# A hybrid decoder layer on eight cores: the FFN's token halves as two column groups of 289, and a halo of four tokens

### What does this kernel compute?

```python
x = x + gate1 * rmsnorm(merged @ w_out, g_post1)
h = rmsnorm(x, g_pre2) * (1.0 + scale2) + shift2
up = h @ w_ffn_up                                                 # (B, T, 2*D_FF)
upc, new_ffn_buf = causal_dwconv(ffn_buf, up, w_ffn_conv, b_ffn_conv)   # width 3
gt, val = jnp.split(upc, 2, axis=-1)
f = jax.nn.gelu(gt, approximate=True) * val
x = x + gate2 * rmsnorm(f @ w_ffn_down, g_post2)
```

### What was edited?

The halo becomes 4 tokens, so the main run has 1,156 columns and both halves 578. Each half is cut into two groups of 289 columns, and each group gets a bank of its own, from the bank's start. A half's columns are thus not contiguous in PSUM any more: where an eviction takes all 578, it reads a view of two stretches of 289 (`half_ps`); where half B's 450 prompt columns are taken alone, the eviction becomes two (`half_parts`: 289 and 161 columns). The stretch for the sample tokens starts in the second bank. The preceding run of the LRU has 1,020 columns.

```diff
-HALO = 3
+HALO = 4
-NA = 577
+SB_ = 578
+NA = SB_
 NB = N - NA
-SB_ = 578
+HG = SB_ // 2
...
     def job(self, b, nb, groups, parts):
-                t = self.MM(self.ap_ps(b, c1 - c0, c0 - base), lhsT, rhs_fn(c0, c1), idx == 0, idx == n - 1, d, fin)
+                t = self.MM(self.ap_ps(b + gi, c1 - c0), lhsT, rhs_fn(c0, c1), idx == 0, idx == n - 1, d, fin)
+    def half_ps(self, b):
+        return self.psf[:, b * 512:(b + 2) * 512].rearrange("p (g n) -> p g n", g=2)[:, :, 0:HG]
+    def half_sb(self, ap):
+        return ap[:, 0:SB_].rearrange("p (g n) -> p g n", g=2)
+    def half_parts(self, b, a1):
+        return [(self.ap_ps(b + g, min(a1, (g + 1) * HG) - g * HG), g * HG, min(a1, (g + 1) * HG))
+                for g in range(2) if a1 > g * HG]
     def rsqrt(self, r, b, nb, n, after):
-        t = self.A(r, self.ap_ps(b, n), AF.Ln, scale=1.0 / D, bias=EPS, after=after)
+        src, dst = (self.half_ps(b), self.half_sb(r)) if n == SB_ else (self.ap_ps(b, n), r)
+        t = self.A(dst, src, AF.Ln, scale=1.0 / D, bias=EPS, after=after)
...
-            "A": dict(c0=0, n=NA, npr=NA, groups=[(0, 512), (512, NA)], o=self.f32v(O_OA, 16, SB_),
+            "A": dict(c0=0, n=NA, npr=NA, groups=[(0, HG), (HG, NA)], o=self.f32v(O_OA, 16, SB_),
-            "B": dict(c0=NA, n=NB, npr=NPR - NA, groups=[(0, 512), (512, NB)], o=self.f32v(O_OB, 16, SB_),
+            "B": dict(c0=NA, n=NB, npr=NPR - NA, groups=[(0, HG), (HG, NB)], o=self.f32v(O_OB, 16, SB_),
...
         def gated(dst, H, b, m, ch, scale, after, free):
-            sq = sq_chunk(self.ap_ps(b, n), n, after, scale=scale)
-            tp = self.A(dst[:, ch, 0:npr], self.ap_ps(b, npr), AF.Copy, scale=self.mod[:, m, ch, 0:1],
-                        after=[after, self.t_mod[m]] + free)
+            sq = sq_chunk(self.half_ps(b), n, after, scale=scale)
+            g = self.mod[:, m, ch, 0:1]
+            if npr == n:
+                tp = self.A(self.half_sb(dst[:, ch, :]), self.half_ps(b), AF.Copy, scale=g,
+                            after=[after, self.t_mod[m]] + free)
+            else:
+                for src, a0, a1 in self.half_parts(b, npr):
+                    tp = self.A(dst[:, ch, a0:a1], src, AF.Copy, scale=g, after=[after, self.t_mod[m]] + free)
...
         def ffn_up(hf, ring, bg, steps, ffree):
-                        ev = [self.A(U[:, 2:2 + npr], self.ap_ps(b, npr), AF.Copy, after=[tok] + free)]
+                        if samp:
+                            ev = [self.A(U[:, 2 + a0:2 + a1], src, AF.Copy, after=[tok] + free)
+                                  for src, a0, a1 in self.half_parts(b, npr)]
+                        else:
+                            ev = [self.A(self.half_sb(U[:, 2:2 + npr]), self.half_ps(b), AF.Copy, after=[tok] + free)]
...
-                        t0 = self.A(C[:, 0:n], self.ap_ps(b, n), AF.Identity,
+                        t0 = self.A(self.half_sb(C), self.half_ps(b), AF.Identity,
...
         def ffn_down(hf, ring, sbank, ft, dfree):
-                                t = self.MM(self.ap_ps(bs[j], a1 - a0, a0), wsl[:, k, j * 128:(j + 1) * 128],
+                                t = self.MM(self.ap_ps(bs[j] + gi, a1 - a0), wsl[:, k, j * 128:(j + 1) * 128],
```

More of the change, by code:

```diff
@@ L307, in job @@
         n = len(parts)
-        base = groups[0][0]
         tok = None
@@ L998, in sq_chunk @@
             sqs["i"] ^= 1
-            return self.A(sqs["buf"][i][:, 0:n], src, AF.Square, scale=scale, after=[sqs["free"][i], after]), i
+            dst = self.half_sb(sqs["buf"][i])
+            return self.A(dst, src, AF.Square, scale=scale, after=[sqs["free"][i], after]), i
         def gated(dst, H, b, m, ch, scale, after, free):
             n, npr = H["n"], H["npr"]
-            sq = sq_chunk(self.ap_ps(b, n), n, after, scale=scale)
-            tp = self.A(dst[:, ch, 0:npr], self.ap_ps(b, npr), AF.Copy, scale=self.mod[:, m, ch, 0:1],
-                        after=[after, self.t_mod[m]] + free)
+            sq = sq_chunk(self.half_ps(b), n, after, scale=scale)
[6 more added lines that the diff above has]
+                    tp = self.A(dst[:, ch, a0:a1], src, AF.Copy, scale=g, after=[after, self.t_mod[m]] + free)
             done = [tp]
             if npr < n:
-                ts = self.A(dst[:, ch, npr:n], self.ap_ps(b, n - npr, npr), AF.Copy, after=[after] + free)
+                ts = self.A(dst[:, ch, npr:n], self.ap_ps(b + 1, n - npr, npr - HG), AF.Copy, after=[after] + free)
                 v = samp3(dst[:, ch, npr:n])
@@ L1019, in sq_mm @@
                 d = [tq] + (self.bfree(b, 2) if first and gi == 0 else [])
-                tk = self.MM(self.ap_ps(b, c1 - c0, c0), self.ones[:], sqs["buf"][i][:, c0:c1], first, fin, d,
+                tk = self.MM(self.ap_ps(b + gi, c1 - c0), self.ones[:], sqs["buf"][i][:, c0:c1], first, fin, d,
                              gi == len(groups) - 1)
@@ L1078, in sq_part @@
                 if k >= 1:
-                    sqp.append(sq_chunk(o[:, k - 1, 0:n], n, x1t[k - 1], sqx))
+                    sqp.append(sq_chunk(self.half_sb(o[:, k - 1, 0:n]), n, x1t[k - 1], sqx))
                 if k >= 2:
@@ L1164, in ffn_up @@
                         U, C = Us[s][gv], Cs[s][gv]
-                        ev = [self.A(U[:, 2:2 + npr], self.ap_ps(b, npr), AF.Copy, after=[tok] + free)]
+                        if samp:
[3 more added lines that the diff above has]
+                            ev = [self.A(self.half_sb(U[:, 2:2 + npr]), self.half_ps(b), AF.Copy, after=[tok] + free)]
                         if samp:
                             us = U[:, 2 + npr:2 + npr + 160].rearrange("p (s t) -> p s t", s=SEQS)
-                            ev.append(self.A(us[:, :, 2:10], samp3(self.ap_ps(b, NSAMP, npr)), AF.Copy,
+                            ev.append(self.A(us[:, :, 2:10], samp3(self.ap_ps(b + 1, NSAMP, npr - HG)), AF.Copy,
                                              after=[tok] + free))
-                        t0 = self.A(C[:, 0:n], self.ap_ps(b, n), AF.Identity,
+                        t0 = self.A(self.half_sb(C), self.half_ps(b), AF.Identity,
                                     scale=cv[:, CV_WFC + 192 + chn:CV_WFC + 192 + chn + 1],
```

### What did one profiled run look like?

How to read it: one execution, slowest core, us unless ns; L and a number is a source line. 1 busy time by engine, 2 the same in 40 slices (tenths; PEclk the granted TensorE clock), 3 DMA queues, 4 the chain that set the end, 5 groups by cost and what they waited for, 6 DMA issues and landing times.

```text
span 2498.9 us, 42199 instructions; the slowest of 8 cores (2483.8 to 2498.9 us)
## 1 busy us (share of the span) xinstructions
PE 2229.4 (89%) x16896; PEld 1138.0 (46%) x16896; DVE 1070.9 (43%) x2210; ACT 915.5 (37%) x1230; POOL 147.2 (6%) x281
## 2 busy tenths in 40 slices
PE   2456588897899999999899999999999999999995
PEld 0122244443445555555345555555555555555552
DVE  0356497995621111111236666541004765663003
ACT  2446487885310000002354454441114444442101
POOL 0000000000000000000000000000000000000000
PEclk8668799998999999999999999999999999999997
DMA  9994565555355555557878976679767997668972
GB/s 225 248 166 69 97 113 98 94 97 100 60 110 93 100 103 93 101 105 153 184 154 170 188 144 132 133 136 182 133 128 144 194 175 136 136 135 162 199 132 93
DMA packets 61968, 338.43 MB, mean 135 GB/s; under 512 B 7504, under 2 KB 8016, under 8 KB 28240
## 3 DMA queue, kind: packets, MB, share of 16 engines
q0 software_dynamic: 39888, 273.17, 61.8%
q1 hardware_dynamic: 21888, 62.56, 7.6%
HBM read 586.69 MB, written 22.17 MB: 244 GB/s over the span
## 4 chain that ended last, share of the span: by engine, by line
PE 76%; DMA 8%; ACT 7%; DVE 6%; issue 3%; another core or an unknown queue 0%; SPq 0%; DVEq 0%; POOL 0%; ACTq 0%; POOLq 0%
PE ps_all L253 76%; ACT sb_R L230 5%; DMA sb_w<-w_ada 4%; DVE sb_R L233 3%; DVE sb_R L236 2%; DMA sb_R<-xp 2%; DMA sb_R<-x1s 2%; ACT L230 1%; DVE sb_R L256 0%; DMA sb_R<-st_pool 0%; ACT sb_rstd L230 0%; DVE sb_R L247 0%; DVE sb_stl L236 0%; DVEq L145 0%
## 5 line engine op out<-in xcount | busy, mean ns | idle before, releaser
L253 PE MATMUL ps_all<-sb_R,sb_w 128*128 128x512 bf16 (+4 forms) x14592 | 2055.1, 302 | 16.0 <-ACT sb_R L230 15.5
L253 PEld LDWEIGHTS ps_all<-sb_R,sb_w 128*128 128x128 bf16 x14592 | 1039.6, 98 | 1013.5 <-issue 48.1
L230 ACT ACTIVATE sb_R<-ps_all 128x128 f32<-128x128 f32 (+6 forms) x416 | 213.2, 545 | 661.9 <-PE ps_all L253 591.3
L236 DVE SCALAR_TENSOR_TENSOR sb_R<-sb_R,sb_cvec 128x450 f32<-128x450 f32 (+3 forms) x576 | 379.4, 705 | 26.2 <-ACT sb_R L230 14.6
L233 DVE TENSOR_TENSOR sb_R<-sb_R 128x577 bf16<-128x577 f32 (+9 forms) x148 | 166.1, 1122 | 175.6 <-ACT sb_R L230 146.4
L230 ACT ACTIVATE sb_R<-sb_R 128x578 f32<-128x578 f32 (+9 forms) x216 | 207.5, 980 | 86.9 <-DMA sb_R<-xp 44.8
L230 ACT ACTIVATE sb_wsm<-ps_all 128x577 bf16<-128x577 f32 (+1 forms) x64 | 41.9, 655 | 443.7 <-PE ps_all L253 443.5
L230 ACT ACTIVATE sb_R<-ps_all,sb_cvec 128x577 f32<-128x577 f32 (+4 forms) x184 | 170.3, 925 | 22.1 <-DVE sb_R L233 15.6
L243 DVE TENSOR_SCALAR sb_mod<-ps_all,sb_cvec 128x17 f32<-128x17 f32 x96 | 18.2, 231 | 350.5 <-PE ps_all L253 349.8
L233 DVE TENSOR_TENSOR sb_R<-sb_R,sb_mod 128x128 f32<-128x128 f32 x96 | 27.9, 291 | 301.1 <-ACT sb_R L230 297.7
L253 PE MATMUL ps_all<-sb_sl,sb_w 128*128 128x17 bf16 x1536 | 45.8, 172 | 94.2 <-DMA sb_w<-w_ada 58.0
(11 more groups left out here) (56 smaller groups left out, 696.5 us busy)
## 6 DMA issues: line engine op xcount, KB each, us to landing
sb_w<-w_ffn_up POOLq DMA_DIRECT2D x96, 1024.0 KB, 10.0
sb_w<-w_ada POOLq DMA_DIRECT2D x48, 1024.0 KB, 9.9
sb_w<-w_ffn_down POOLq DMA_DIRECT2D x48, 1024.0 KB, 9.8
sb_w<-w_in POOLq DMA_DIRECT2D x36, 1024.0 KB, 11.8
sb_w<-w_out POOLq DMA_DIRECT2D x16, 1024.0 KB, 9.7
sb_R<-xm SPq DMA_DIRECT2D x4, 2312.0 KB, 91.4
sb_R<-xp SPq DMA_DIRECT2D x4, 2048.0 KB, 43.2
sb_w<-w_lru_up POOLq DMA_DIRECT2D x8, 1024.0 KB, 7.7
```

Of the source, the lines that this page charges most:

```text
L230: return self.P.op("act", lambda e: e.activation(out=out, in_=in_, func=func, **kw), after)
L236: return self.P.op("dve", lambda e: e.scalar_tensor_tensor(out=out, in0=in0, scalar=scalar, in1=in1, op0=op0, op1=op1), after)
L253: return self.P.op("pe", lambda e: e.matmul(out, lhsT=lhsT, rhs=rhs, start=start, stop=stop), after, signal)
```

### How long did it take before?

| what | value |
|---|---|
| time, median of 3 (lowest to highest) | 2496.94 us (2496.76 to 2498.63) |
| profiled execution: own time, span of the slowest core | 2500.47 us, 2498.9 us |
| PE (matmul) busy | 2229.4 us, 89% |
| weight load busy | 1138.0 us, 46% |
| DVE, ACT busy | 1070.9 us (43%), 915.5 us (37%) |
| chain that ended last | PE 76%, DMA 8%, ACT 7%, DVE 6% |
| mean granted TensorE clock, slowest core | 0.950 |

### What happened to the run time?

About level: a run takes 0.36% more time than it did.

The changed kernel takes 2507.65 us (median of 10) against 2498.7 us for the kernel before in the same runs: a ratio of 1.0036, 95% interval 1.0025 to 1.0047. It is about 9 us slower, where 18 us less were forecast. In some executions of either kernel the cores of a die ran at a lower granted clock and the time was longer; they count in the medians, and no ratio of this document uses them.

The account below looks back on a forecast made before the run. The prediction took TensorE to bound the kernel where the change acts: 3.6 ns less per pair over 5,216 pairs saves about 18 us, one more halo token adds under 1 us, giving 2479 us, range 2456 to 2500.

Parts of the forecast that it names:

- case against it: Half-B pairs: 6 ns for every group clearly under 512 columns, pair 252.9 ns, kernel 2514 us; chance of slower 0.13.
- TensorE bounds the token halves: In the half-B stretches TensorE is busy throughout at clock 1.00, so a saving per matmul goes straight into the end time.
- The overhead of a pair is partly that of the short matmul: Down projection, 512 and 66 columns: of 8.8 ns overhead a pair, about 6 ns is the short matmul's, 2.6 the wide one's.
- The three-group stage: Merge gates, groups of 512, 512 and 131 columns: 492.5 ns against 481.3, leaving about 6 ns for the short matmul.
- Two groups of 289 cost what two wide groups cost: Pairs of both halves: 240.8 + 5.2 = 246.0 ns, 3.6 ns less, about 18 us over 5,216 pairs.

### Why was the prediction wrong?

The kernel went from 2498.7 to 2507.65 us, where 2479 were forecast. A pair, the two matmuls on one block of weights, should have fallen from 249.6 to 246.0 ns and rose to 251.25. The main cause is the width of 289: in one run, in the same stage and on the same rows, two groups of 289 cost 1.6 ns a pair more than 288 and 290, which cost what 512 and 66 cost. The prediction made three steps and named one case against it.

**TensorE bounds the token halves, and a saving per pair goes straight into the end time.** Right for the up and down projections, and so does a loss: 1.67 ns more per pair (249.6 to 251.25 ns by the up projection's evictions) over 5,216 pairs are 8.7 us, and the kernel became 9 us slower (ratio 1.0036). The granted clock stayed at 1.00 there and the extra evictions found idle time on ScalarE. With the halo of four tokens alone the kernel took 0.9997 of the time before, so the halo isn't part of it. Two of the sums are slightly off: 3.6 ns over 5,216 pairs are 18.8 us, not 18, and 8.8 ns are 46 us, not 44.

**The overhead of a pair is partly that of the short matmul.** This is the step that failed. The prediction compared 8.8 ns of overhead for 512 and 66 columns with 5.2 ns for 512 and 509 elsewhere and put the difference on the short group. But the two stages differ in something else: there the rows of the moving operand are 2,048 bytes apart and all begin at a multiple of 16 bytes, here they are 1,156 apart and begin 0, 4, 8 and 12 bytes past one. With rows 1,152 bytes apart, 512 and 64 columns and 288 and 288 both took 245.0 ns a pair: 240 ns for 576 columns and 2.5 ns for each matmul, short or not. With the same 512 and 64 columns and rows 1,156 bytes apart it was 248.1 ns, and with 512 and 66 read from aligned rows alone, the pair fell from 249.6 to 246.4 ns with the short group still in it. The three-group stage that seemed to confirm the short matmul's price has rows 2,312 bytes apart, half of them 8 bytes off a multiple of 16; its price was not tested apart. The Trainium skill, "TensorE: Matmul & The Clock Gate", section "Wait — 56ns, not 53.3ns?", gives a fixed cost of about 2.5 ns for a matmul at the full clock. This case's aligned rows agree (5.0 ns for two); the rest of the overhead isn't on that page.

**Two groups of 289 cost what two wide groups cost, 5.2 ns of overhead.** They had 10.4 ns, and this is where the loss comes from. In one kernel, in the same stage and at the same rows, 512 and 66 took 20.22 us for 81 pairs, 288 and 290 took 20.22, and 289 and 289 took 20.35, 1.6 ns a pair, nearly the whole loss of 1.67. At rows held to one alignment the groups of 289 cost 1.5 to 4.1 ns a pair more than 288 and 290. At aligned rows one matmul of 257 columns took what one of 258 did, 0.9 ns above 256. Rounding both 289 up to 290 would give only 0.8 of the 1.6 ns (two columns at the full clock). Rounding them up to 292, and 290 and 66 to 292 and 68, would give all of it at the kernel's own rows, where 576 columns took 248.1 ns, 578 took 249.6 and 289 twice 251.25; but at aligned rows 260 columns cost 0.9 ns more than 257. So it is shown that 289 twice is dear, and not whether its oddness or such a coarser step is charged, nor whether the reading of the rows or the writing of the result pays it. An odd start costs too: 256 columns from column 289 took 0.9 ns more than from 288. The two prices don't simply add: with both groups 289 wide and the second start moved to an even column, only 0.2 of the 1.67 ns went and the ratio was 1.0028. Two groups of 292, the second from the odd column 285, came to 1.0083.

**The case against it.** The prediction named a price on groups clearly under 512 columns, 252.9 ns a pair and 2514 us, and gave a slower kernel 0.13. The direction came out and about half of the size, 1.67 ns a pair instead of 3.3, but by chance: width below 512 costs nothing, since 288 and 290 equals 512 and 66. Oddness and row alignment were not weighed at all, though 289 could be read from the diff and the 1,156 bytes from the listing.

The whole kernel with 288 and 290 was not run; what it would take, the time of the kernel before, is an estimate from the pair's price. How the alignment of the rows changes the price of a pair was not settled.

### What carries over to other kernels?

When two stages show a different overhead per matmul, compare the addresses of their moving operands before the widths of their groups: a row spacing of 1,156 bytes cost 3.2 ns a pair here against aligned rows with the same groups. Cut columns into even groups from even starts; a balanced split in itself changed a pair by 0.5 ns at most (288 and 290 against 512 and 66) where TensorE was the bound. A term that rests on a comparison of two stages needs the list of everything in which they differ.

### What did the hardware show that was not expected?

- A pair of matmuls over 576 columns took 245.0 ns as 288 and 288 and as 512 and 64: the overhead is 2.5 ns for each matmul at either width, at a granted clock of 1.00.
- Odd edges have a price: 257 columns as 258 (0.9 ns above 256), a start at column 289 the same, 289 and 289 up to 4.1 ns above 288 and 290. With the halo alone the output projection of half B, which then starts at column 578 instead of 577, fell from 4.24 to 4.21 us for 17 pairs.
- Rows that begin off a multiple of 16 bytes cost 1.4 to 1.9 ns a pair with 512 and 66 columns, and going through all four places in turn took 250.0 ns, 2.4 ns above the mean of the four alone (247.6).
